# A two-network transformer kernel: order of work at the seams of blocks, one root for a double norm, and a GpSimd split begun later

### What does this kernel compute?

```python
def rmsnorm(x, g):
    return x * lax.rsqrt(jnp.mean(x * x, axis=-1, keepdims=True) + 1e-6) * g

def first_block(x, ...):            # even, conv0, fox, conv1
    for layer in range(2):
        h = rmsnorm(x, attn_norm[layer])
        x = x + (even_mixer(h, ...) if layer == 0 else odd_mixer(h, ...))
        x = x + conv_glu_ffn(rmsnorm(x, ffn_norm[layer]), ...)
    return rmsnorm(x, final_norm)   # followed at once by the norm of glu0

def second_block(x, ...):           # glu0, hgrn, glu1, kv, glu2, dilated, glu3
    for layer in range(2):
        if layer == 1:
            k, v = _shared_kv(x, kv_norm, w_kv, k_gain)
        x = x + 0.5 * _swiglu(_rms(x, norm_gain[layer, 0]), ...)
        h = _rms(x, norm_gain[layer, 1])
        x = x + (_hgrn2(h, ...) if layer == 0 else _dilated_attention(h, ..., k, v, rel_bias))
        x = x + 0.5 * _swiglu(_rms(x, norm_gain[layer, 2]), ...)
    return x
```

### What does the change do?

At a seam behind a feed-forward block VectorE no longer splits the second chunk of the next block before it adds the residual; it does so behind the normed input. In a feed-forward block TensorE runs the projection of step 1 before it clears banks 4 to 7, and its loop is shifted by half a turn, with the order of projections and output products kept. The two one-column averages of the squares remain only in the blocks that read them (even, fox, hgrn, kv). At glu0 the second average comes after the projection of step 1; both norms share one root and one reciprocal (the second sum is added to the first, scaled by epsilon), and the scaling of x by the final norm makes its own reciprocal later. In even and dilated half of the second chunk stands ahead of the averages. In kv and dilated GpSimd's split of the second chunk waits for the last piece of the normed input.

```diff
--- before.py
+++ after.py
@@ -157,7 +157,8 @@
         vecs = sb("vecs", [P, VEC_ROWS])
         gain2 = sb("gain2", [P, KT])
         convv = sb("convv", [P, 2, CONV_ROWS])
-        eps_c, one_c = sb("eps_c", [P, 1]), sb("one_c", [P, 1])
+        eps_two, one_c = sb("eps_two", [P, 2]), sb("one_c", [P, 1])
+        eps_c, eps_sq = eps_two[:, 0:1], eps_two[:, 1:2]
         mean_d = sb("mean_d", [P, P])
         zero16 = sb("zero16", [1, P], BF16)
         ident = sb("ident", [P, P])
@@ -200,7 +201,7 @@
         top[0] = F0
         ff_a = take(2, 2, 260)
         fin_x2, fin_s, fin_q = DK[:, 0:8, :], DK[:, 8:14, :], DK[:, 14, :]
-        fin_rb, fin_vb, fin_rc, fin_vc = DK[:, 15, :], DK[:, 16, :], DK[:, 17, 0:2], DK[:, 17, 2:4]
+        fin_rb, fin_std = DK[:, 15, :], DK[:, 16, :]
         ff_c, ff_b, ff_s, ff_g = take(2, 2, T), take(2, 2, T), take(2, 2, T), take(2, 2, T)
 
 
@@ -674,20 +675,21 @@
             pair_out(U - 1)
 
 
+        TOKEN_MAJOR = ("even", "fox", "hgrn", "kv")
+
         def pe_stats(pe, b):
 
-            st = info[b]["st"]
-            pe.wait_ge(ssq_new, st)
-            nc.tensor.matmul(bank[7][:, 0:T], mean_d[:, :], ssq[:, :], start=True, stop=True)
-            nc.tensor.matmul(bank[7][:, T:T + 1], ssq[:, 0:P], mean_d[:, 0:1], start=True, stop=True)
-            nc.tensor.matmul(bank[7][:, T + 1:T + 2], ssq[:, P:T], mean_d[:, 0:1], start=True,
-                             stop=True).then_inc(stat_new, 1)
-            if b == FINAL:
-                pe.wait_ge(fin_dve, 3)
-                nc.tensor.matmul(bank[6][:, 0:T], mean_d[:, :], fin_q, start=True, stop=True)
-                nc.tensor.matmul(bank[6][:, T:T + 1], fin_q[:, 0:P], mean_d[:, 0:1], start=True, stop=True)
-                nc.tensor.matmul(bank[6][:, T + 1:T + 2], fin_q[:, P:T], mean_d[:, 0:1], start=True,
-                                 stop=True).then_inc(fin_stat, 1)
+            pe.wait_ge(ssq_new, info[b]["st"])
+            last = nc.tensor.matmul(bank[7][:, 0:T], mean_d[:, :], ssq[:, :], start=True, stop=True)
+            if b in TOKEN_MAJOR:
+                nc.tensor.matmul(bank[7][:, T:T + 1], ssq[:, 0:P], mean_d[:, 0:1], start=True, stop=True)
+                last = nc.tensor.matmul(bank[7][:, T + 1:T + 2], ssq[:, P:T], mean_d[:, 0:1], start=True, stop=True)
+            last.then_inc(stat_new, 1)
+
+        def pe_final_stats(pe):
+
+            pe.wait_ge(fin_dve, 4)
+            nc.tensor.matmul(bank[6][:, 0:T], mean_d[:, :], fin_q, start=True, stop=True).then_inc(fin_stat, 1)
 
         def pe_half(pe, n, B, mode, h, width=CW, tiles=None, acts=None, freed=(), ks=range(KT)):
 
@@ -825,9 +827,12 @@
                 parts["kv"]["pe_late"](pe)
             if info[b]["prep"]["kind"] != "regain":
                 pe_stats(pe, b)
-            for y in range(4, 8):
+            ff_in(pe, 1, 1, n + 2, F, None)
+            if b == FINAL:
+                pe_final_stats(pe)
+            for y in (4, 5, 7, 6):
                 if y == 6 and b == FINAL:
-                    pe.wait_ge(fin_dve, 5)
+                    pe.wait_ge(fin_act, 9)
                 if y == 7 and info[b]["prep"]["kind"] != "regain":
                     pe.wait_ge(std_new, info[b]["st"])
                 nc.tensor.matmul(bank[y][:, 0:4], zero16[:, :], zero16[:, 0:4], start=True, stop=False,
@@ -835,14 +840,16 @@
 
             def turn(j0, m0, it):
                 for s in range(2):
-                    m = m0 + 3 * s
-                    ff_in(pe, j0 + s, (1 + s) % 2, m, F, None, it)
-                    ff_out(pe, j0 + (s - 1), s, m + 2, F, it)
+                    ff_out(pe, j0 + s, s, m0 + 3 * s, F, it)
+                    ff_in(pe, j0 + (2 + s), s, m0 + 3 * s + 1, F, None, it)
 
             with pe.Fori(0, LOOPED) as i:
-                turn(2 * i + 1, n + 2, i)
-            turn(2 * LOOPED + 1, n + 2 + CHUNKS_TURN * LOOPED, None)
-            ff_out(pe, NJ - 1, (NJ - 1) % 2, n + 3 * NJ - 1, F, None, True)
+                turn(2 * i, n + 4, i)
+            last = n + 4 + CHUNKS_TURN * LOOPED
+            ff_out(pe, NJ - 3, 0, last, F)
+            ff_in(pe, NJ - 1, 0, last + 1, F, None)
+            ff_out(pe, NJ - 2, 1, last + 3, F)
+            ff_out(pe, NJ - 1, 0, last + 4, F, None, True)
 
         def dve_ff_step(dve, b, j, par, F, first, conv, it=None):
 
@@ -895,7 +902,7 @@
             if it is not None:
                 split_lo(dve, nc.vector, m + 5, it)
             elif not first:
-                lo_until(dve, m + 5)
+                lo_until(dve, m + (5 if par else 4))
 
         def chunk_of_step(b, j, first):
 
@@ -997,36 +1004,28 @@
             dve.wait_ge(sum_step, s0 + 2)
             nc.vector.tensor_tensor(ssq[:, :], ssum[:, 4, :], ssum[:, 5, :], ALU.add).then_inc(ssq_new, 1)
             if b == FINAL:
+                lo_until(dve, info[b]["c0"] + 2)
                 dve.wait_ge(fin_act, 8)
                 nc.vector.tensor_tensor(fin_s[:, 0:4, :], fin_x2[:, 0:4, :], fin_x2[:, 4:8, :], ALU.add).then_inc(fin_dve, 1)
                 dve.wait_ge(fin_dve, 1)
                 nc.vector.tensor_tensor(fin_s[:, 4:6, :], fin_s[:, 0:2, :], fin_s[:, 2:4, :], ALU.add).then_inc(fin_dve, 1)
                 dve.wait_ge(fin_dve, 2)
                 nc.vector.tensor_tensor(fin_q, fin_s[:, 4, :], fin_s[:, 5, :], ALU.add).then_inc(fin_dve, 1)
+                dve.wait_ge(fin_dve, 3)
+                dve.wait_ge(ssq_new, info[b]["st"])
+                nc.vector.scalar_tensor_tensor(fin_q, ssq[:, :], EPS, fin_q, ALU.mult, ALU.add).then_inc(fin_dve, 1)
             lo_until(dve, info[b]["c0"] + 3)
 
         def dve_rs(dve, b):
             st = info[b]["st"]
-            dve.wait_ge(std_new, st)
             if b == FINAL:
-                nc.vector.reciprocal(fin_rc, std_c[:, :])
-                nc.vector.reciprocal(fin_rb, std_b[:, :]).then_inc(fin_dve, 1)
-                dve.wait_ge(fin_dve, 4)
-                dve.wait_ge(fin_stat, 1)
-                nc.vector.tensor_tensor(fin_vc, bank[6][:, T:T + 2], fin_rc, ALU.mult)
-                nc.vector.tensor_tensor(fin_vb, bank[6][:, 0:T], fin_rb, ALU.mult).then_inc(fin_dve, 1)
-                dve.wait_ge(fin_dve, 5)
-                nc.vector.tensor_tensor(fin_vc, fin_vc, fin_rc, ALU.mult)
-                nc.vector.tensor_tensor(fin_vb, fin_vb, fin_rb, ALU.mult).then_inc(fin_dve, 1)
                 dve.wait_ge(fin_act, 9)
-                nc.vector.reciprocal(std_c[:, :], fin_vc)
-                nc.vector.reciprocal(std_b[:, :], fin_vb).then_inc(fin_dve, 1)
-                dve.wait_ge(fin_dve, 7)
-                nc.vector.tensor_tensor(rs_c[:, :], std_c[:, :], fin_rc, ALU.mult)
-                nc.vector.tensor_tensor(rs_b[:, :], std_b[:, :], fin_rb, ALU.mult).then_inc(rs_new, 1)
+                nc.vector.reciprocal(rs_b[:, :], fin_std).then_inc(rs_new, 1)
                 dve.wait_ge(rs_new, st)
                 return
-            nc.vector.reciprocal(rs_c[:, :], std_c[:, :])
+            dve.wait_ge(std_new, st)
+            if b in TOKEN_MAJOR:
+                nc.vector.reciprocal(rs_c[:, :], std_c[:, :])
             nc.vector.reciprocal(rs_b[:, :], std_b[:, :]).then_inc(rs_new, 1)
             dve.wait_ge(rs_new, st)
 
@@ -1037,6 +1036,9 @@
 
         def dve_final(dve):
 
+            dve.wait_ge(std_new, info[FINAL]["st"])
+            nc.vector.reciprocal(fin_rb, std_b[:, :]).then_inc(fin_dve, 1)
+            dve.wait_ge(fin_dve, 5)
             for t in range(KT):
                 nc.vector.scalar_tensor_tensor(x[:, t, :], x[:, t, :], vecs[:, GAIN_ROW["final"] + t:GAIN_ROW["final"] + t + 1],
                                                fin_rb, ALU.mult, ALU.mult)
@@ -1083,17 +1085,19 @@
             for i in range(4):
                 nc.scalar.activation(sq[:, 2 * i:2 * i + 2, :], x[:, 2 * i:2 * i + 2, :], ACT.Square).then_inc(sq_new, 1)
             if b == FINAL:
+                hi_until(act, info[b]["c0"] + 2)
                 for t in range(KT):
                     nc.scalar.activation(fin_x2[:, t, :], x[:, t, :], ACT.Square,
                                          scale=vecs[:, GAIN_ROW["final"] + t:GAIN_ROW["final"] + t + 1]).then_inc(fin_act, 1)
             hi_until(act, info[b]["c0"] + 3)
             act.wait_ge(stat_new, r["st"] + 1)
-            nc.scalar.activation(std_c[:, :], bank[7][:, T:T + 2], ACT.Sqrt, bias=eps_c[:, :])
+            if b in TOKEN_MAJOR:
+                nc.scalar.activation(std_c[:, :], bank[7][:, T:T + 2], ACT.Sqrt, bias=eps_c[:, :])
             nc.scalar.activation(std_b[:, :], bank[7][:, 0:T], ACT.Sqrt, bias=eps_c[:, :]).then_inc(std_new, 1)
             if b == FINAL:
-                act.wait_ge(fin_dve, 6)
-                nc.scalar.activation(fin_vc, fin_vc, ACT.Sqrt, bias=eps_c[:, :])
-                nc.scalar.activation(fin_vb, fin_vb, ACT.Sqrt, bias=eps_c[:, :]).then_inc(fin_act, 1)
+                act.wait_ge(fin_stat, 1)
+                act.wait_ge(const_set, 4)
```

(12 more changed lines are left out.)

### What does the profiler show before the change?

The page is one execution under the profiler, slowest core; times in us unless marked ns, Lnnn a source line. Parts: engine busy times, 40 slices in busy tenths (PEclk is TensorE's granted clock), DMA queues, the critical chain, the costliest instruction groups (busy, mean ns, idle before and its releaser), DMA issues.

```text
span 1959.4 us, 36173 instructions
## 1 busy us (share of the span) xinstructions
PE 1900.0 (97%) x15544; PEld 1817.2 (93%) x15544; DVE 1198.6 (61%) x1396; ACT 977.2 (50%) x1146; POOL 119.9 (6%) x54
## 2 busy tenths in 40 slices
PE   7999999999999999999999999999999988999999
PEld 7979999898999999999999999888999987779999
DVE  6677666655766775558567555533555566646554
ACT  6365444545444454445455343776644456655433
POOL 0000000010000000000000000343000021220000
PEclk9999999999999999999999999999999999999999
DMA  6315544533554545554335554455555546435552
GB/s 264 130 44 177 189 170 159 188 134 108 174 189 170 186 151 187 177 175 169 125 108 193 173 191 172 157 172 173 179 187 179 186 160 179 112 99 187 189 174 105
DMA packets 57977, 320.53 MB, mean 164 GB/s; under 512 B 6144, under 2 KB 19536, under 8 KB 20752
## 3 DMA queue, kind: packets, MB, share of 16 engines
q1 hardware_dynamic: 55968, 314.76, 46.7%
q10 hardware_dynamic: 1904, 4.24, 0.6%
HBM read 317.85 MB, written 1.12 MB: 163 GB/s over the span
## 4 chain that ended last, share of the span: by engine, by line
PE 83%; DVE 8%; ACT 5%; issue 2%; DMA 1%; SPq 0%; ACTq 0%; DVEq 0%
PE bank L395 26%; PE bank L397 25%; PE bank L396 25%; DVE lo L345 3%; ACT hi L339 2%; PE bank L462 1%; DVE xl L963 1%; PE bank L1900 1%; PE bank L499 1%; PE bank L2251 1%; DVE arena L555 0%; DMA ring<-in_ev_in 0%; PE bank L480 0%; DVE x L973 0%; DMA ring<-in_dq 0%
## 5 line engine op out<-in xcount | busy, mean ns | idle before, releaser
L395 PE MATMUL bank<-xh,hi 128*128 128x256 f32 x2960 | 849.0, 287 | 19.8 <-DVE lo L368 9.9
L396 PE MATMUL bank<-xl,hi 128*128 128x256 f32 x2960 | 841.6, 284 | 0.0
L397 PE MATMUL bank<-xh,lo 128*128 128x256 f32 x2960 | 841.3, 284 | 0.0
L345 DVE TENSOR_TENSOR lo<-ring,hi 128x2048 fp32r<-128x2048 f32 x272 | 619.6, 2283 | 306.4 <-ACT hi L339 306.1
L339 ACT ACTIVATE hi<-ring 128x2048 fp32r<-128x2048 f32 x290 | 549.1, 1898 | 428.1 <-PE bank L397 420.2
L395 PEld LDWEIGHTS bank<-xh,hi 128*128 128x128 f32 x2960 | 570.6, 193 | 29.5 <-issue 23.9
L396 PEld LDWEIGHTS bank<-xl,hi 128*128 128x128 f32 x2960 | 570.9, 193 | 2.0 <-issue 1.5
L397 PEld LDWEIGHTS bank<-xh,lo 128*128 128x128 f32 x2960 | 570.7, 193 | 0.3
L395 PE MATMUL bank<-gh,hi 128*128 128x256 f32 x1056 | 299.1, 283 | 2.1 <-DVE gl L893 2.1
L396 PE MATMUL bank<-gl,hi 128*128 128x256 f32 x1056 | 298.8, 283 | 0.0
L397 PE MATMUL bank<-gh,lo 128*128 128x256 f32 x1056 | 298.8, 283 | 0.0
(11 more groups left out here) (266 smaller groups left out, 1879.1 us busy)
## 6 DMA issues: line engine op xcount, KB each, us to landing
ring<-in_ffn_in SPq DMA_DIRECT2D x132, 1024.0 KB, 4.9
ring<-in_ffn_out SPq DMA_DIRECT2D x66, 1024.0 KB, 4.8
ring<-in_kv SPq DMA_DIRECT2D x24, 1024.0 KB, 4.9
ring<-in_hg_in SPq DMA_DIRECT2D x16, 1024.0 KB, 5.0
ring<-in_od_in SPq DMA_DIRECT2D x12, 1024.0 KB, 4.8
ring<-in_dq SPq DMA_DIRECT2D x12, 1024.0 KB, 5.0
ring<-in_ev_in SPq DMA_DIRECT2D x10, 1024.0 KB, 6.5
arena<-rel_rows SPq DMA_DIRECT2D x24, 256.0 KB, 3.6
```

Of the source, the lines that this page charges most:

```text
L345: ns.tensor_tensor(lo[n % RING][:, 0:w], ring[n % RING][:, 0:w], hi[n % RING][:, 0:w].bitcast(F32), ALU.subtract).then_inc(lo_ok[lo_by[n]], 1)
L395: nc.tensor.matmul(out_, lh, rh, start=start, stop=False, **kw)
L396: nc.tensor.matmul(out_, lh, rl, start=False, stop=False, **kw)
L397: return nc.tensor.matmul(out_, ll, rh, start=False, stop=stop, **kw)
```

### How fast was the old version?

| what | before |
|---|---|
| median of 3 runs (lowest, highest) | 1962.42 us (1961.6, 1965.95) |
| the profiled execution's own time | 1961.88 us |
| its span in the trace | 1959.4 us |
| TensorE matmul busy | 1900.0 us, 97% |
| VectorE busy | 1198.6 us, 61% |
| ScalarE busy | 977.2 us, 50% |
| GpSimd busy | 119.9 us, 6% |
| mean of one low split of a chunk on VectorE / on GpSimd | 2283 ns / 4669 ns |
| granted TensorE clock, mean of the core | 0.995 |

### What was predicted before the run?

TensorE, busy 97% of the span, was taken as the bound, so only idle gaps at block seams pay. 2.3 + 2.8 + 2 + 1.5 + 0.5 + 1.3 - 3.5 = 6.9 us, taken as about 6: 1956.4 us, range 1951 to 1961.5.

### What happened to the run time?

Change in run time: +0.26%.

The changed kernel takes 1968.18 us in the median of 12 runs (1966.25 to 1971.93), the kernel before 1962.31 us in its 12 runs beside it; the ratio is 1.0026 with a 95% interval of 1.0016 to 1.0035, about 5 us. The profiled executions lie further apart, 1969.94 against 1961.88 us, with spans of 1968.0 and 1959.4 us.

A forecast was written before the change was run, and what follows sets the result against it.

The forecast's parts named there:

- GpSimd's later split gains 1.5 us at the dilated block and 0.5 at the keys: Seams into both blocks: GpSimd's 4.59 us split no longer stretches low parts to 3.83 us; 1.5 and 0.5 us gained.
- Half of the 2.7 us of waiting for the sums of squares goes: Seams between blocks: TensorE's 2.7 us wait for the sum of squares is halved, a gain of 1.3 us.
- The residual ahead of the split gains 2 us at fox, glu0 and hgrn: Those seams: two 4.40 us splits no longer precede the normed input's low part; about 2 of 6.5 us waiting go.
- The open chain at glu0 costs about 8 us and the seam loses 3.5: At glu0, root to low part lies open before the first output product; 3.7 us of bank waits go, 3.5 lost.
- Late clearing and fewer averages, 2.3 and 2.8 us: Step 1 ahead of clearing removes 2.3 us behind ScalarE's root; seven pairs of statistics matmuls go, 0.4 us each, 2.8.
- The strongest way to the other side, 1967 us: Glu0's chain costs 12 us instead of 8, GpSimd's late split stalls keys and dilated 3 us each; slower given 0.08.

### Why was the prediction wrong?

The prediction was 1956.4 us, a gain of 6; measured was 1968.18, a loss of about 5. The main cause is GpSimd's split, the subtraction that makes the low part of a weight chunk, put behind the normed input. At the keys (the block kv) it ran beside VectorE's sums of squares, stretched two of them from 1.23 and 0.69 us to 4.56 and 4.87, and made TensorE idle 8.0 us and restart at half clock. With GpSimd's wait alone taken out the kernel took 1959.86 us, by its ratio to the kernel before 0.36% less than the changed kernel. The second cause is the seam into the block fox, where VectorE's own split now comes behind the residual and TensorE waits 4.9 us for it: with VectorE's split put back ahead of the residual at that one seam the kernel took 1963.78 us, 0.16% less. With both put back it took 1956.86 us, 7 us below the kernel before. Point by point:

- *GpSimd's later split gains 1.5 us at the dilated block and 0.5 at the keys.* This is the step that failed most. The trace before showed that a GpSimd split holds two-input operations of VectorE: a pair of low parts of the normed input took 3.83 us instead of 0.87. The prediction moved the split and asked only when its own result would come. It didn't ask which operations of VectorE would run beside it in its new place: the sums of squares, two inputs each, on the way to TensorE. The keys and the block after them lost 6.3 us, the dilated block 2.7. (The wait for the late split itself at the dilated block was foreseen: 1.4 us predicted, 1.6 measured.) The Trainium skill, on its page "SBUF — State Buffer", section "SBUF: two separate sides", says that VectorE and GpSimd share one pair of ports as an exclusive lock, that an operation of VectorE with two inputs in SBUF wants it against a GpSimd operation that reads there, and that whoever starts first keeps it for the whole instruction. The trace agrees: the held sums end 1.08 and 0.56 us after the GpSimd split they met, while additions with one input in a bank kept 0.69 us beside a running split (the one at 1227.50 in the kernel before).
- *Half of the 2.7 us of waiting for the sums of squares goes.* It grew to 11.4 us for the same reason, 8.0 at the keys and 3.4 at the dilated block. With GpSimd's wait taken out 1.4 us were left, so this term was right but for the hold.
- *The residual ahead of the split gains 2 us at fox, glu0 and hgrn.* Right at glu0 and hgrn: the waits of 1.02 and 1.25 us for the low part of the normed input are gone there, although only one of the two splits that stood ahead of the residual at glu0 moved. (The other 3.5 us that this wait lost, at the keys and the dilated block, came from GpSimd's move.) Wrong at fox: TensorE had no wait to lose there before, and its first piece weaves the second chunk in, so the split is on TensorE's path, and the new order made a wait of 4.9 us.
- *The open chain at glu0 costs about 8 us and the seam loses 3.5.* The chain was read rightly, link for link: TensorE waited 7.2 us for the first gated product. From TensorE's first matmul of glu0 to its first of hgrn the block lost 1.1 us, or 2.3 without the wait at its end that the new order of the residual removed; 3.5 was too much.
- *Late clearing and fewer averages, 2.3 and 2.8 us.* The 6.0 us of waiting before banks 4 to 7 are cleared fell to 0.4. Where the rest of the change acts alone, glu1 and glu3 gained 1.3 and 1.2 us, and so did conv0 with the old order at fox put back (1.2 us), clearing and averages together. The price of 0.4 us a pair of averages was an estimate and wasn't measured alone.
- *The strongest way to the other side, 1967 us.* It named the right place, GpSimd's late split, with the wrong mechanism: a wait for the split itself, where it was a wait for the sums that the split holds. That its time came out nearly right is luck, as the chain at glu0 did not cost the 12 us that it counted and fox was not in it.
- *The clock.* The prediction charged stalls at their length. After the 8.0 us stall TensorE ran 5.5 us at a granted clock of 0.50, 1.2 GHz, and after the 4.9 us at fox 5.2 us at 0.61.

That the kernel with both put back ends near the forecast is luck too: it lacks the late split that was to gain 2 us, and the clearing and the averages gave 1.2 to 1.3 us in each of the three blocks named, where 0.6 and 0.4 were counted.

What stays open is the dilated block. It lost 2.7 us in the changed kernel and still 2.5 with GpSimd's wait taken out, when its sums were quick again (1.23 and 0.69 us); in the run with fox alone put back it lost 1.15, though its own code was that of the changed kernel. With GpSimd's wait taken out TensorE's wait for the first normed queries grew from 0.8 to 3.0 us there, and the granted clock was 0.66 in the stretch 40 to 50 us behind the first residual, against 0.83 before. That the averages behind half of the second chunk cause it was not tried.

### What carries over to other kernels?

When an operation of GpSimd is moved, list what VectorE does in the new place as carefully as in the old one: the hold moves with it, and here it was worst where VectorE's held operation ends on TensorE's path. An order that helps at most seams must be looked at seam by seam, since one that consumes its chunks differently (two woven together) turns the same delay into a stall. A stall costs more than its length where the clock is low behind it: here an 8.0 us stall was followed by 5.5 us at half clock. And a mark that the change itself moves cannot be used to time the blocks on its two sides.

### What did the runs show of the hardware that was not expected?

GpSimd and VectorE held each other in both directions. A split of GpSimd that takes 4.60 us when it starts first took 6.49 us when VectorE's 2.28 us split had begun 0.16 us before it, in the run with GpSimd's split behind the sums. And the hold repeats: in the changed kernel GpSimd began its next split 0.57 us after the first one had ended, while VectorE's first sum was still running, so the next sum met that split and was held too. A very small operation pays the same: before, in the dilated block, an operation of VectorE on 128x3 took 1.72 us beside a running split of GpSimd, and 0.17 us after the change, with no split beside it.
